# Residual rows loaded into idle weight buffers, and small operations for two tiles at once, in the last stage of a decoder step

**Profiler page.** The page is one execution under the profiler, slowest core; times in us unless marked ns, Lnnn a source line. Parts: engine busy times, 40 slices in busy tenths (PEclk is TensorE's granted clock), DMA queues, the critical chain, the costliest instruction groups (busy, mean ns, idle before and its releaser), DMA issues. The chain is left out here.

```text
span 2937.5 us, 47854 instructions
## 1 busy us (share of the span) xinstructions
PE 2730.8 (93%) x17669; PEld 1458.6 (50%) x17669; DVE 1979.8 (67%) x4072; ACT 835.8 (28%) x1765; POOL 377.5 (13%) x532
## 2 busy tenths in 40 slices
PE   8999999999999899997899869999999999999950
PEld 4555555555555488884454424444444444444420
DVE  5777667776677666665987666666665666566649
ACT  2222222222222265563443302122222222222222
POOL 1112111121111103341000000000000000000023
PEclk9999999999999999998999979999999999999975
DMA  8322232223332175647564559999999999999968
GB/s 310 134 83 82 100 124 104 82 82 100 117 111 82 49 214 166 198 145 242 190 220 159 205 203 403 411 415 410 415 409 413 409 412 414 410 409 413 406 233 347
DMA packets 192263, 722.00 MB, mean 246 GB/s; under 512 B 63008, under 2 KB 99888, under 8 KB 166576
## 3 DMA queue, kind: packets, MB, share of 16 engines
q1 hardware_dynamic: 161152, 610.19, 54.1%
q0 software_dynamic: 23568, 85.34, 8.5%
q10 hardware_dynamic: 7456, 25.37, 2.4%
HBM read 616.48 MB, written 171.47 MB: 268 GB/s over the span
## 5 line engine op out<-in xcount | busy, mean ns | idle before, releaser
L386 PE MATMUL z_ps<-w_in,xT 128*128 128x512 f32 x1792 | 790.4, 594 | 2.4 <-DMA w_in<-in_w_in_dram 2.4
L386 PEld LDWEIGHTS z_ps<-w_in,xT 128*128 128x128 f32 x1792 | 333.0, 191 | 380.0 <-issue 380.0
L2081 PE MATMUL a_ps<-w_gate,xT 128*64 128x512 f32 x1024 | 456.7, 599 | 3.4 <-DVE hidden L2181 2.8
L2081 PE MATMUL a_ps<-w_up,xT 128*64 128x512 f32 x1024 | 456.7, 599 | 0.0
L2165 DVE COPY hiddenT<-h_ps 128x384 f32<-128x384 f32 x64 | 35.7, 557 | 377.3 <-PE h_ps L2099 377.3
L2081 PEld LDWEIGHTS a_ps<-w_gate,xT 128*64 128x64 f32 x1024 | 135.8, 138 | 287.3 <-issue 286.3
L1413 PE MATMUL o_ps<-w_out,catT 128*128 128x512 f32 x512 | 232.1, 607 | 12.7 <-DMA catT<-scratch_catT 11.8
L2109 PE MATMUL ya_ps<-w_down,hiddenT 128*64 128x512 f32 x1024 | 235.5, 602 | 1.3 <-ACT y L2038 1.3
L2090 PE MATMUL b_ps<-w_gate,xT 128*32 128x256 f32 x2048 | 233.4, 380 | 0.0
L2090 PE MATMUL b_ps<-w_up,xT 128*32 128x256 f32 x2048 | 233.4, 380 | 0.0
L2177 DVE RECIPROCAL sig_a<-sig_a 64x512 f32<-64x512 f32 x64 | 214.1, 3345 | 2.2
(11 more groups left out here) (376 smaller groups left out, 4104.6 us busy)
## 6 DMA issues: line engine op xcount, KB each, us to landing
w_gate<-in_w_expert_gate_dram SPq DMA_DIRECT2D x64, 2048.0 KB, 9.1
w_up<-in_w_expert_up_dram SPq DMA_DIRECT2D x64, 2048.0 KB, 15.2
w_down<-in_w_expert_down_dram SPq DMA_DIRECT2D x64, 2048.0 KB, 16.0
scratch_y_slots<-y ACTq DMA_DIRECT2D x64, 384.0 KB, 10.4
scratch_y_slots<-blank POOLq DMA_DIRECT2D x6, 2688.0 KB, 15.2
w_in<-in_w_in_dram SPq DMA_DIRECT2D x7, 2048.0 KB, 18.0
scratch_att<-att_rows SPq DMA_DIRECT2D x48, 264.0 KB, 2.3
parts<-scratch_att SPq DMA_DIRECT2D x16, 792.0 KB, 5.8
```

The costliest lines, as they stand in the source:

```text
L386: last = nc.tensor.matmul(z_ps[(u + g) % 2][:], xT[:, u, t, :], w_in[:, t, Z_COLUMN[g]:Z_COLUMN[g] + 512], start=(t == 0), stop=(t == KT - 1))
L2081: last = nc.tensor.matmul(a_ps[k * WIDE:(k + 1) * WIDE, :], xT[:, u, c, 0:WIDE], w[:, u, c, :], start=(c == 0), stop=(c == KT - 1))
```

**Old kernel.**

| | before |
|---|---|
| time, median of 3 | 2938.78 us |
| time of the profiled execution | 2939.26 us |
| its span | 2937.5 us |
| TensorE busy | 2730.8 us (93%) |
| VectorE busy | 1979.8 us (67%) |
| transfers, mean over the span | 246 GB/s |
| start of `combine` on VectorE | 2840.14 us |
| first sum, last operation of VectorE in it | 2850.39 us, 2934.08 us |

**Reference program.**

```python
def moe_apply(h, experts, gates, w_g, w_u, w_d):
    ...
    def run(args):
        xs, e = args
        return (jax.nn.silu(xs @ w_g[e]) * (xs @ w_u[e])) @ w_d[e]

    yb = lax.map(run, (xb, blk_expert)).reshape(nblk * blk, D)
    contrib = (yb[slot].astype(jnp.float32) * gates.reshape(-1)[order][:, None]).astype(h.dtype)
    return jnp.zeros_like(h).at[tok_sorted].add(contrib)

def rmsnorm(x, g):
    xf = x.astype(jnp.float32)
    y = xf * lax.rsqrt(jnp.mean(xf * xf, axis=-1, keepdims=True) + RMS_EPS)
    return (y * g.astype(jnp.float32)).astype(x.dtype)
...
        xp = xp + channel_mixer(rmsnorm(xp, norm_ffn_g[l]), ...)
        xs = xs + channel_mixer(rmsnorm(xs, norm_ffn_g[l]), ...)
...
    y_prompt = rmsnorm(xp, norm_final_g)
    y_sample = rmsnorm(xs, norm_final_g)
```

**Change tried.** The residual rows of the 16 prompt tiles no longer go through six buffers of `combine`. The buffers of the gate and up weights stay allocated until the end, and SyncE loads the rows into them during the experts' last two blocks: eight tiles into the first buffers once the second-to-last block's gate and up products are done, eight into the second once the last block's are. `combine` sums, scales and stores in that place, and loads only the gain and the 8 sample rows. The mean, root, reciprocal and refinement are taken for two tiles at once, on 128 x 2 elements instead of 128 x 1; the order of the passes on VectorE is changed to suit.

```diff
@@ experts(nc, A, S, R, W, held)
             down(2 * n + 1, 1, 2)
+            sp.wait_ge(b_done, 2 * n + 1)
+            for t in range(TILES):
+                if t == TILES // 2:
+                    sp.wait_ge(b_done, 2 * n + 2)
+                sp.dma_start(held[t], S["res"][t * P:t * P + P, :]).then_inc(res_loaded, 16)
+            sp.wait_ge(res_loaded, 16 * TILES)
@@ combine(nc, A, S, R, held)
-        acc = sb("acc7", [P, DEEP, D])
+        sample_rows = sb("sample_rows7", [NS, D])
...
+        def rows(n):
+            return sample_rows[:] if n == TILES else held[n]
+
+        def of_pair(i):
+            return (slice(0, size(2 * i)), i % 2, slice(0, min(2, TILES + 1 - 2 * i)))
...
-            for n in range(2):
-                load(n)
-            sp.dma_start(gain[:], A["norm_final_g"].unsqueeze(0).broadcast_to([P, D])).then_inc(gain_in, 16)
-            for n in range(2, DEEP):
-                load(n)
-            for n in range(TILES + 1):
-                store(n)
-                if n >= 1 and n - 1 + DEEP <= TILES:
-                    load(n - 1 + DEEP)
+            sp.dma_start(gain[:], A["norm_final_g"].unsqueeze(0).broadcast_to([P, D])).then_inc(gain_in, 16)
+            sp.dma_start(sample_rows[:], S["res"][SEQ:SEQ + NS, :]).then_inc(sample_in, 16)
+            for n in range(TILES + 1):
                 sp.wait_ge(out_ready, n + 1)
...
+                    sp.dma_start(A["y_prompt"][n * P:(n + 1) * P, :], rows(n)).then_inc(out_stored, 16)
+            sp.wait_ge(out_stored, 16 * (TILES + 1))
...
         @block.scalar
...
+                nc.scalar.activation(junk[0:m, :], rows(n), ACT.Square, accum_out=square_sum[0:m, i % 2, n % 2:n % 2 + 1])\
+                  .then_inc(squared, 1)
+                if n % 2 == 1 or n == TILES:
+                    act.wait_ge(mean_ready, i + 1)
+                    if i >= 2:
+                        act.wait_ge(guessed, i - 1)
+                    nc.scalar.activation(root[of_pair(i)], mean[of_pair(i)], ACT.Sqrt).then_inc(rooted, 1)
...
         @block.vector
...
-            for n in range(TILES + 1):
-                add(n, 0)
-                if n:
-                    take_mean(n - 1)
-                add(n, 1)
-                if n:
-                    normalise(n - 1)
-            take_mean(TILES)
+            for i in range(PAIRED):
+                add(2 * i, 0)
+                if i:
+                    take_mean(i - 1)
+                add(2 * i, 1)
+                if i:
+                    refine(i - 1)
+                    normalise(2 * i - 2)
+                if 2 * i + 1 < TILES:
+                    add(2 * i + 1, 0)
+                    add(2 * i + 1, 1)
+                if i:
+                    normalise(2 * i - 1)
+            take_mean(PAIRED - 1)
+            refine(PAIRED - 1)
             normalise(TILES)
@@ build
+            held = [W[name][:, u].rearrange("p t f -> p (t f)")[:, D * c:D * c + D]
+                    for u in range(2) for name in ("gate", "up") for c in range(4)]
+            with ExitStack() as of_down:
+                W["down"] = of_down.enter_context(nc.sbuf_tensor("w_down", [P, 2, FF // P, D], F32))
+                experts(nc, A, S, R, W, held)
+            combine(nc, A, S, R, held)
```

More of the change, by code:

```diff
@@ L1903, in _, with experts @@
             chain(nc.vector.tensor_copy(R["block_expert"][:, 0:P], expert_ps))
-def experts(nc, A, S, R, W):
+def experts(nc, A, S, R, W, held):
     with ExitStack() as ctx:
@@ L1953, in experts @@
             sem(n + "6") for n in ("slot_steps", "ramp_ready", "late_ready", "late_done"))
+        res_loaded = sem("res_loaded6")
         y_copied, carried, still_ready = sem("y_copied6"), sem("carried6"), sem("still_ready6")
@@ L2275, with combine @@
 DEEP = 6
-def combine(nc, A, S, R):
+def combine(nc, A, S, R, held):
     with ExitStack() as ctx:
@@ L2284, in combine @@
         part = [[sb(f"part{u}{k}", [P, D]) for k in range(2)] for u in range(DEEP)]
-        acc = sb("acc7", [P, DEEP, D])
+        sample_rows = sb("sample_rows7", [NS, D])
         junk = sb("junk7", [P, D], BF16)
-        square_sum, mean, root, guess, tmp, rstd = (sb(n, [P, 2]) for n in ("ssq7", "mean7", "root7", "guess7", "tmp7", "rstd7"))
+        square_sum, mean, root, guess, tmp, rstd = (
+            sb(n, [P, 2, 2]) for n in ("ssq7", "mean7", "root7", "guess7", "tmp7", "rstd7"))
         still, carrier = sb("still7", [1, 1]), sb("carrier7", [1, 1])
-        gain_in, still_ready, carried = sem("gain_in"), sem("still_ready7"), sem("carried7")
-        res_in, out_stored = ([sem(f"{n}{u}") for u in range(DEEP)] for n in ("res_in7", "out_stored7"))
+        gain_in, sample_in, out_stored = sem("gain_in"), sem("sample_in7"), sem("out_stored7")
+        still_ready, carried = sem("still_ready7"), sem("carried7")
         parts_in = [[sem(f"part_in{u}{k}") for k in range(2)] for u in range(DEEP)]
-        added, summed, squared, mean_ready, rooted, guessed, steps, rstd_ready, out_ready = (
-            sem(n + "7") for n in ("added", "summed", "squared", "mean_ready", "rooted", "guessed", "steps",
-                                   "rstd_ready", "out_ready"))
+        added = sem("added7")
+        summed, squared, mean_ready, rooted, guessed, steps, rstd_ready, out_ready = (
+            sem(n + "7") for n in ("summed", "squared", "mean_ready", "rooted", "guessed", "steps", "rstd_ready", "out_ready"))
         block = ctx.enter_context(nc.Block())
@@ L2297, in combine @@
         turn = lambda n: n // DEEP
+        ordinal = lambda n: n
+        PAIRED = TILES // 2 + 1
+        def rows(n):
+            return sample_rows[:] if n == TILES else held[n]
+        def of_pair(i):
+            return (slice(0, size(2 * i)), i % 2, slice(0, min(2, TILES + 1 - 2 * i)))
         @block.sync
         def _(sp):
[L2301 to L2308, removed]
+            sp.dma_start(gain[:], A["norm_final_g"].unsqueeze(0).broadcast_to([P, D])).then_inc(gain_in, 16)
+            sp.dma_start(sample_rows[:], S["res"][SEQ:SEQ + NS, :]).then_inc(sample_in, 16)
+            for n in range(TILES + 1):
                 sp.wait_ge(out_ready, n + 1)
                 if n == TILES:
-                    sp.dma_start(A["y_sample"], acc[0:NS, u, :]).then_inc(out_stored[u], 16)
+                    sp.dma_start(A["y_sample"], rows(n)).then_inc(out_stored, 16)
                 else:
-                    sp.dma_start(A["y_prompt"][n * P:(n + 1) * P, :], acc[:, u, :]).then_inc(out_stored[u], 16)
-            for n in range(2):
-                load(n)
-            sp.dma_start(gain[:], A["norm_final_g"].unsqueeze(0).broadcast_to([P, D])).then_inc(gain_in, 16)
-            for n in range(2, DEEP):
-                load(n)
-            for n in range(TILES + 1):
-                store(n)
-                if n >= 1 and n - 1 + DEEP <= TILES:
-                    load(n - 1 + DEEP)
-            for u in range(DEEP):
-                sp.wait_ge(out_stored[u], 16 * len(range(u, TILES + 1, DEEP)))
+                    sp.dma_start(A["y_prompt"][n * P:(n + 1) * P, :], rows(n)).then_inc(out_stored, 16)
+            sp.wait_ge(out_stored, 16 * (TILES + 1))
         @block.gpsimd
@@ L2344, in _ @@
             for n in range(TILES + 1):
-                u, m, c = n % DEEP, size(n), slice(n % 2, n % 2 + 1)
+                i, m = n // 2, size(n)
                 act.wait_ge(summed, n + 1)
-                if n >= 2:
-                    act.wait_ge(mean_ready, n - 1)
+                if i >= 2:
+                    act.wait_ge(mean_ready, i - 1)
                 if n:
                     act.wait_ge(squared, n)
[L2351 to L2355, removed]
+                nc.scalar.activation(junk[0:m, :], rows(n), ACT.Square, accum_out=square_sum[0:m, i % 2, n % 2:n % 2 + 1])\
+                  .then_inc(squared, 1)
+                if n % 2 == 1 or n == TILES:
+                    act.wait_ge(mean_ready, i + 1)
+                    if i >= 2:
+                        act.wait_ge(guessed, i - 1)
+                    nc.scalar.activation(root[of_pair(i)], mean[of_pair(i)], ACT.Sqrt).then_inc(rooted, 1)
         @block.vector
@@ L2360, in add @@
                 u, m = n % DEEP, size(n)
[L2361 to L2364, removed]
+                if k == 0 and n == TILES:
+                    dve.wait_ge(sample_in, 16)
+                if k:
+                    dve.wait_ge(added, ordinal(n) + 1)
                 dve.wait_ge(parts_in[u][k], 16 * turn(n) + 16)
-                nc.vector.scalar_tensor_tensor(acc[0:m, u, :], part[u][k][0:m, :], R["gates"][0:m, n, k:k + 1],
-                                               acc[0:m, u, :], ALU.mult, ALU.add).then_inc(added if k == 0 else summed, 1)
@@ L2369, in take_mean @@
[L2369 to L2374, removed]
-            def normalise(n):
[L2377 to L2384, removed]
+                nc.vector.scalar_tensor_tensor(rows(n), part[u][k][0:m, :], R["gates"][0:m, n, k:k + 1],
```

(27 more changed lines are left out.)

**Predicted.** In the last stage, VectorE was taken to set the pace once fed, with full transfers feeding it too slowly before. About 8 us from an earlier start plus 7 us from pairs made 15 us: 2924 us, 8 times in 10 between 2919 and 2930.

**After the run.** The edit hardly moved the run time (-0.4%).

| | before | after |
|---|---|---|
| time, median of 7 runs each | 2940.50 us | 2929.45 us |
| ratio, 95% interval | | 0.996 (0.9949 to 0.9972) |
| span of the profiled execution | 2937.5 us | 2927.9 us |
| `combine`: first operation of VectorE | 2840.14 us | 2844.12 us |
| from there to the end of the span | 97.36 us | 83.78 us |

The kernel is faster by 0.4%: 8 to 15 us by the interval. In the two profiles the last stage is 97.36 - 83.78 = 13.6 us shorter, and it begins 4.0 us later. That delay is older than the change: the last block's second products already end 4.1 us later (2821.32 against 2817.22), and the first output projection, before which all code is the same, starts at 1350.7 instead of 1343.6 us. In the seven profiles of this study the stage begins between 2837.24 and 2844.38 us.

The account below looks back on a forecast made before the run.

Parts of the forecast that it names:

- The loads are hidden: Experts' end: 8.4 MB of residual loads, 20 us at 416 GB/s, finish by 2837.4, before the last result store lands at 2838.97.
- The case in which it would have ended slower: Experts' closing wait: residual loads at say 175 GB/s land near 2865, 26 us late; time about 2950 us; slower 0.03.
- The start of the stage: Last stage: first sum near 2846, third tile near 2851.2 instead of 2861.26, 2.2 us still owed: gain about 8 us.
- VectorE sets the pace: Last stage: once it has its data, VectorE takes 4.68 us from one tile's first sum to the next.
- the pairs' term: Later in the last stage: one small chain serves two tiles, about 0.9 us less a pair, eight pairs, 7 us.

**Why the prediction was right on the time and wrong on one step.**

The prediction was a gain of 15 us to 2924 us, between 2919 and 2930. Measured: 2929.45 us, a ratio of 0.996 (0.9949 to 0.9972), 0.55 us inside the upper end of the range; two of the seven runs lie above 2930. The 15 us were taken off 2938.78 us, the median of the three runs known then; that of seven is 2940.50. In the profiles, one execution of each kernel, the last stage went from 97.36 to 83.78 us, 13.6 us less, and that lies inside the interval of the times.

The main cause: the residual rows, 8.4 MB, moved out of a stage whose transfers were full into a stretch where they were nearly idle, and this did two things: it fed VectorE earlier at the start, and it made room for the pairs of tiles to pay. Alone, the early rows shortened the stage by 6.0 us (to 91.39); the pairs alone by 0.4 us (to 96.95, ratio 0.9999, 0.9981 to 1.0018); together they gave 13.6 us. With the rows of only eight of the 16 tiles early, and pairs, the stage took 88.26 us.

- **The loads are hidden: right.** Between 2812 and 2826 us the transfers went from 62 to 394 GB/s, and the last block's products and its result store stayed 21.63 us apart (21.75 before), the wait for that store 3.25 us (3.26 before). The case in which it would have ended slower, loads at some 175 GB/s that hold up the end of the experts, did not come.
- **The start of the stage: right, a little smaller.** The prediction had the third tile's sum 11.1 us into the stage; it came after 11.60 us, from 21.12 us before. The new order leaves one wide pass and one small chain, 2.2 us, for later; with these taken off that is 7.3 us of gain, 8 predicted. Two smaller errors cancel in part: the first sum came 5.41 us into the stage and not 5.9, and the first four sums took 6.2 us and not 5.2, as VectorE waited 0.2 to 0.5 us for each further gather. The reason given held too: before, gathered and residual rows shared the rate, and the first four sums, each waiting for its gather, started about 2.5 us apart (2850.39, 2852.91, 2855.37, 2857.89), though the gathers were issued 1.3 us apart; with the rows away and the same distance of issue they started 1.5 to 1.8 us apart. The Trainium skill says so in "DMA: Bandwidth & Descriptors", section "Issuing engines are not separate DMA queues": transfers run on the same 16 engines, whichever engine issued them. These gaps agree.
- **"VectorE sets the pace" once fed, and each pair's small chain is therefore worth 0.9 us by itself: wrong.** VectorE's 4.68 us a tile was already less than the transfers needed: 2.1 MB at 419 GB/s are 5.0 us. VectorE did not wait there because loads and gathers ran up to six tiles ahead, a lead that was being used up: the residual loads were issued 5.02 us apart, and their lead over VectorE shrank from 12.1 us at the seventh tile to 9.1 us at the sixteenth. With pairs and the rows loaded in the last stage, VectorE waited 7.4 us for residual rows and a pair took 9.96 us, the 10.0 us that 4.19 MB take at 420 GB/s. With all 16 loads issued at the start the same waits fell on the gathered rows (20.0 against 20.4 us of waits in all), so late issue was not the reason. With only 16 of 128 result rows stored, each load issued behind the same store, a pair took 8.57 us and the stage 90.20 us. The two terms of the sum came out near because the change does both parts at once, which the prediction did not name as the condition of its second term: with the rows away a pair moves 3.1 MB, 7.5 us at 419 GB/s, under VectorE's 8.42 us.
- **The size of the pairs' term: 7 us predicted, about 5.7 measured.** From the third tile's first sum to VectorE's last operation 71.55 us became 68.10 us; with the 2.2 us left over from the start that is 5.65 us. An undisturbed pair saves 0.94 us (9.36 to 8.42), as priced. What is missing are two waits for gathers, 0.56 and 0.72 us, that the sum took as none. The two gains, 7.3 and 5.65 us, and 0.6 us less behind VectorE's last operation (2.8 us to the end of the span, 3.4 before) make up the 13.6 us.
- **The rest of the distance to 2924 us lies ahead of the stage, in the profiled execution.** That execution reached the stage 4.0 us later than that of before. In seven profiles of kernels that are the same up to the last blocks of the experts, the stage begins anywhere from 2837.24 to 2844.38 us. The prediction took none of this drift into its point. That the median of the seven runs missed the point by this drift is likely and not shown, as one execution of each kernel was profiled.

Open remains how much of the two late gathers is GpSimd's doing; no run took it apart. The trace allows an estimate. Ahead of the first, an addition of one element on GpSimd ended 1.04 us later than its usual 0.18 us would have it. The second, the last gather of the seventh tile, was issued at 2866.11, 4.6 us later than at the 2.57 us a tile that GpSimd kept while VectorE stood still before the change. Either delay is longer than the wait that followed it, 0.56 and 0.72 us. But the second gather also took 9.4 us from its issue to its sum, against 4.7 to 5.6 us for the first six, so the transfers have a share in it.

**What to carry to other kernels.**

Where a stage runs on an engine at full step and its transfers are full as well, work out the bytes per tile over the measured rate and set it beside the engine's time per tile: a kernel can show no wait and still be at the edge of both, as buffers filled earlier hide the slower one. An engine's saving there is worth little until bytes leave the stage, and bytes moved into an idle stretch before it make such a saving pay. Transfers that are full are no sign by themselves: with small stores they ran at 419 GB/s and VectorE still kept its own pace. Price two parts of a change together, not one by one.

**What the runs showed of the hardware.**

GpSimd's own work, when it starts inside one of VectorE's wide passes, ends behind that pass. Its timeline in the kernel after the change: a tiny addition and the issue of a gather while VectorE waits, the addition again inside a pass, an issue that starts together with a pass (2851.02), and one that starts inside a pass (2859.97 to 2861.25):

```profile
2847.07 0.18 POOL L2338 TENSOR_TENSOR carrier<-still 1x1 f32<-1x1 f32 x1
2847.40 0.96 POOL L2340 DMA_INDIRECT part<-scratch_y_slots,slots  x1 [0.15 <-issue]
...
2849.63 1.22 POOL L2338 TENSOR_TENSOR carrier<-still 1x1 f32<-1x1 f32 x1
2851.01 0.96 POOL L2340 DMA_INDIRECT part<-scratch_y_slots,slots  x1
...
2860.14 1.95 POOL L2340 DMA_INDIRECT part<-scratch_y_slots,slots  x1
```

The addition of one element, started 0.10 us into a pass of 1.28 us (2849.53), took 1.22 us instead of 0.18 and ended 0.04 us after that pass; the issue of a gather took 1.95 instead of 0.96 us. A pass beside it is not enough: the issue at 2851.01, which started with the pass, took 0.96 us. Of the 34 issues after the change 23 started more than 0.1 us into a pass, and each of them ended 0.7 to 0.9 us behind that pass; the other 11 took 0.94 to 0.97 us. So the mean issue was 1.12 us before the change (14 of 34 inside a pass), 1.26 us after it, and 1.65 us with the rows early and single tiles (27 of 34). After the change GpSimd no longer waits for buffers to come free, while the transfers at the start of the stage run at 327 GB/s; so its issue may be what the gathers there wait for, which no run took apart.

The Trainium skill's "SBUF — State Buffer", section "SBUF: two separate sides", tells of one pair of ports that VectorE and GpSimd share under an exclusive lock for a whole instruction, also for VectorE operations with two inputs in SBUF against a GpSimd operation that reads SBUF. The addition that ends just behind the pass agrees with that.
